# The first expert block's rows: picked from x on TensorE instead of gathered by DMA

### What is the reference?

```python
g_val, g_idx = lax.top_k(g_prob, 1)
...
e_val, e_idx = lax.top_k(in_group, MOE_TOPK)          # 2 of 4 experts in the group
e_w = jax.nn.softmax(e_val, axis=-1) * g_val
...
hid = silu(einsum('td,edf->tef', t, w1)) * einsum('td,edf->tef', t, w3)
out = einsum('tef,efd->td', hid * combine[..., None], w2)
```

### Which lines change?

For the first block, VectorE builds for each tile of 128 tokens a 128 x 128 matrix with 1/rms of the token where its slot is the column, and TensorE multiplies it into x: eight products of 512 columns, into banks 7 and 5. ScalarE and VectorE copy the halves into `yo[0]`, from which the first block is turned. The index products come behind them and the gathers start at the second block. The six filler products are gone, the gate copies of VectorE and the two exponentials of ScalarE change places, and the load of slot 4 in the second layer waits for the gather of the second block.

```diff
         R = xg[0].rearrange("p (n r) -> p n r", n=8)
+        first_rows = [xgT[1][:, c * NT:(c + 1) * NT, :] for c in range(2)]
         Bm = mv(8, NB)
...
                     sp.wait_ge(sem("n_tr.3"), count("n_tr.3", KD))
-                    sp.wait_ge(sem("gath1_0"), 16)
+                    sp.wait_ge(sem("gath1_1"), 16)
                     load_expert(1, 4, 4)
...
                                             bounds_check=SEQ - 1, oob_is_err=False).then_inc(sem(f"gath{l}_{b % 2}"), 16)
-                for b in range(RUNS):
+                for b in range(1, RUNS):
                     gather(b)
...
                 busy(1)
+                for tt in range(NT):
+                    pe.wait_ge(sem(f"d_sel.{l}"), count(f"d_sel.{l}", tt + 1))
+                    for hh in range(2):
+                        last = mm(bank[7 - 2 * hh][:], first_rows[0][:, tt, :], x[:, tt, hh * 512:(hh + 1) * 512], tt, NT)
+                        if tt == NT - 1:
+                            last.then_inc(sem(f"pe_sel.{l}"), 1)
                 for n in range(2 * NT):
...
                     par = b % 2
-                    pe.wait_ge(sem(f"gath{l}_{par}"), 16 * (b // 2) + 16)
+                    if b == 0:
+                        pe.wait_ge(sem(f"a_sel.{l}"), count(f"a_sel.{l}", 1))
+                        pe.wait_ge(sem(f"d_row.{l}"), count(f"d_row.{l}", 1))
+                    else:
+                        pe.wait_ge(sem(f"gath{l}_{par}"), 16 * ((b + 1) // 2))
+                    rows = yo[0] if b == 0 else xg[par]
                     for hh in range(2):
...
                             kk_ = hh * 4 + k
-                            last = pe.transpose(bank[hh][:, k * P:(k + 1) * P], xg[par][:, kk_:D:KD], ident[:])
+                            last = pe.transpose(bank[hh][:, k * P:(k + 1) * P], rows[:, kk_:D:KD], ident[:])
                         last.then_inc(sem(f"pe_t.{l}"), 1)
...
 
-                busy(6)
-                pe.wait_ge(sem(f"d_idx.{l}"), count(f"d_idx.{l}", 1))
                 turn_rows(0)
...
                 parts_out(2 + 2 * l, rt_parts, router_bank(l))
-                act.wait_ge(sem(f"d_g.{l}"), count(f"d_g.{l}", 1))
-                act.activation(gsh, gsh, ACT.Exp).then_inc(sem(f"a_r.{l}"), 1)
-                act.wait_ge(sem(f"d_e.{l}"), count(f"d_e.{l}", 1))
-                act.activation(g2, g2, ACT.Exp).then_inc(sem(f"a_r.{l}"), 1)
+                act.wait_ge(sem(f"pe_sel.{l}"), count(f"pe_sel.{l}", 1))
+                copy(yo[0][:, 0:512], bank[7][:]).then_inc(sem(f"a_sel.{l}"), 1)
 
...
 
-                act.wait_ge(sem(f"d_idx.{l}"), count(f"d_idx.{l}", 1))
                 turned(0)
+                act.wait_ge(sem(f"d_g.{l}"), count(f"d_g.{l}", 1))
+                act.activation(gsh, gsh, ACT.Exp).then_inc(sem(f"a_r.{l}"), 1)
+                act.wait_ge(sem(f"d_e.{l}"), count(f"d_e.{l}", 1))
+                act.activation(g2, g2, ACT.Exp).then_inc(sem(f"a_r.{l}"), 1)
                 gate_tanh(0)
...
                 red(slf, picked, ALU.add)
+                for tt in range(NT):
+                    for c in range(2):
+                        dve.tensor_scalar(first_rows[c][:, tt, :], iota[:], slf[:, c, tt:tt + 1], rstd[:, i, tt:tt + 1],
+                                          ALU.is_equal, ALU.mult)
+                    dve.drain()
+                    dve.tensor_tensor(first_rows[0][:, tt, :], first_rows[0][:, tt, :], first_rows[1][:, tt, :], ALU.add
+                                      ).then_inc(sem(f"d_sel.{l}"), 1)
                 ts_(nearest, slf, -0.5 * (P - 1), TO_BLOCK, ALU.add, ALU.add)
...
                                           ALU.is_equal, ALU.mult).then_inc(sem(f"d_r.{l}"), 1)
+                def turned(b):
+                    par = b % 2
+                    dve.wait_ge(sem(f"pe_t.{l}"), count(f"pe_t.{l}", b * 2 + 1))
+                    if due(b - 1):
+                        dve.wait_ge(sem(f"pe_h.{l}"), count(f"pe_h.{l}", b - 1))
+                    for k in range(4):
+                        dve.tensor_scalar(xgT[par][:, k, :], bank[0][:, k * P:(k + 1) * P], acol[:, i, k:k + 1],
+                                          modcol[:, 3 * i, k:k + 1], ALU.mult, ALU.add)
+                    dve.drain().then_inc(sem(f"t_ev0.{l}"), 1)
+
+                gate(i, (2, 3), gatebc)
                 dve.memset(xg[1], 0.0)
+                dve.wait_ge(sem(f"pe_sel.{l}"), count(f"pe_sel.{l}", 2))
+                dve.tensor_copy(yo[0][:, 512:], bank[5][:]).then_inc(sem(f"d_row.{l}"), 1)
                 dve.wait_ge(sem(f"pe_idx.{l}"), count(f"pe_idx.{l}", 1))
...
                 dve.drain().then_inc(sem(f"d_idx.{l}"), 1)
+                turned(0)
 
...
                 dve.drain().then_inc(sem(f"over_ids.{l}"), 1)
-                gate(i, (2, 3), gatebc)
-
-                def turned(b):
-                    par = b % 2
-                    dve.wait_ge(sem(f"pe_t.{l}"), count(f"pe_t.{l}", b * 2 + 1))
-                    if due(b - 1):
-                        dve.wait_ge(sem(f"pe_h.{l}"), count(f"pe_h.{l}", b - 1))
-                    for k in range(4):
-                        dve.tensor_scalar(xgT[par][:, k, :], bank[0][:, k * P:(k + 1) * P], acol[:, i, k:k + 1],
-                                          modcol[:, 3 * i, k:k + 1], ALU.mult, ALU.add)
-                    dve.drain().then_inc(sem(f"t_ev0.{l}"), 1)
 
...
 
-                turned(0)
                 hidden(0)
```

More of the change, by code:

```diff
@@ L82 @@
     "d_pick": 1, "pe_pick": 1, "a_pick": 1, "d_last": 1, "pe_sc": 2 * NT,
+    "d_sel": NT, "pe_sel": 2, "a_sel": 1, "d_row": 1,
     "yg_0": 32, "yg_1": 32, "yg_2": 32, "yg_3": 32,
@@ L100 @@
     "d_pick": ("d_v", 1), "pe_pick": ("pe_dt", 1), "a_pick": ("a_dt", 1), "d_last": ("d_a", 1), "pe_sc": ("pe_cs", 2),
+    "d_sel": ("d_cs", 1), "pe_sel": ("pe_par", 2), "a_sel": ("a_c", 2), "d_row": ("d_ada", 2),
     "out_stored": ("first_w", 48), "wq0_in": ("x_in", 16), "wkv0_in": ("sums_stored", 16),
```

### Where does the old version spend its time?

One profiled execution on the slowest core, in us unless ns is written; L12 is line 12 of the kernel. 1 busy time (PEld: TensorE's weight loads), 2 busy tenths in 40 slices (PEclk: granted clock), 3 DMA queues, 4 the chain that ended last, 5 costly groups with the idle time before them and its releaser, 6 DMA issues.

```text
span 1282.9 us, 15214 instructions
## 1 busy us (share of the span) xinstructions
PE 1195.9 (93%) x4951; PEld 640.1 (50%) x4951; DVE 660.9 (52%) x1418; ACT 377.5 (29%) x960; POOL 187.3 (15%) x281
## 2 busy tenths in 40 slices
PE   5999999999999999997999987998889998899997
PEld 3566656666656654444344433444554444444432
DVE  2368667677686764356322344158765425432235
ACT  2134444444444421030221113113264442122110
POOL 1012323232323230001000020101200000100002
PEclk9999999999999999997999998999999999899999
DMA  9940983716526334695899978000380006599995
GB/s 328 338 126 25 365 298 116 254 69 200 201 69 245 143 152 152 252 364 220 347 423 421 420 298 267 0 1 1 85 309 1 1 34 259 200 414 422 421 418 213
DMA packets 102425, 284.51 MB, mean 222 GB/s; under 512 B 18407, under 2 KB 51479, under 8 KB 86096
## 3 DMA queue, kind: packets, MB, share of 16 engines
q1 hardware_dynamic: 82816, 246.18, 51.1%
q10 hardware_dynamic: 13488, 21.52, 5.0%
q0 software_dynamic: 6048, 15.91, 3.5%
HBM read 270.76 MB, written 27.33 MB: 232 GB/s over the span
## 4 chain that ended last, share of the span: by engine, by line
PE 66%; issue 11%; DVE 9%; DMA 4%; ACT 3%; DVEq 3%; SPq 2%; POOL 1%; ACTq 0%; POOLq 0%
PE bank L752 53%; DMA wts<-in_moe_w 3%; PE bank L923 2%; DVE work L1790 2%; DMA work<-in_ada_w 1%; PE bank L1321 1%; PE bank L1101 1%; DVE wts L1790 1%; PE bank L1063 1%; SPq L467 1%; POOL work L742 1%; ACT xn L1741 1%; DVE xn L2394 1%; PE bank L1334 1%; ACT work L1407 1%
## 5 line engine op out<-in xcount | busy, mean ns | idle before, releaser
L752 PE MATMUL bank<-wts 128*128 128x512 f32 (+1 forms) x1312 | 458.6, 502 | 7.0 <-DVE x_res L2272 6.5
L752 PE MATMUL bank<-wts,work 128*128 128x512 f32 (+1 forms) x1088 | 378.2, 599 | 13.5 <-DVEq L2184 6.8
L752 PEld LDWEIGHTS bank<-wts 128*128 128x128 f32 x1312 | 245.3, 191 | 183.0 <-issue 167.9
L752 PEld LDWEIGHTS bank<-wts,work 128*128 128x128 f32 (+1 forms) x1088 | 147.6, 167 | 218.1 <-issue 204.2
L1790 DVE SCALAR_TENSOR_TENSOR work<-work,bank 128x256 f32<-128x256 f32 x58 | 24.3, 419 | 172.7 <-ACT work L1625 151.8
L752 PE MATMUL bank<-work 128*64 128x512 f32 (+2 forms) x336 | 105.1, 578 | 7.8 <-DVE work L2148 4.6
L1407 ACT ACTIVATE work<-bank 128x512 f32<-128x512 f32 (+2 forms) x122 | 63.6, 538 | 157.7 <-PE bank L752 114.8
L1790 DVE SCALAR_TENSOR_TENSOR work<-work 128x512 f32<-128x512 f32 (+5 forms) x123 | 94.1, 766 | 27.3 <-ACT work L1694 19.2
L1790 DVE SCALAR_TENSOR_TENSOR wts<-wts,cond 128x1024 f32<-128x1024 f32 x68 | 87.8, 1292 | 4.1
L1625 ACT ACTIVATE work<-bank 128x256 f32<-128x256 f32 x26 | 10.0, 384 | 227.9 <-PE bank L752 227.9
L712 POOL DMA_INDIRECT work<-xn_rows,work x26 | 26.1, 1004 | 261.4 <-PE bank L1101 217.0
(11 more groups left out here) (244 smaller groups left out, 1314.1 us busy)
## 6 DMA issues: line engine op xcount, KB each, us to landing
wts<-in_moe_w SPq DMA_DIRECT2D x90, 1024.0 KB, 22.8
wts<-in_ada_w SPq DMA_DIRECT2D x10, 4096.0 KB, 13.6
work<-in_moe_w SPq DMA_DIRECT2D x24, 1024.0 KB, 24.0
wts<-in_ssd_w_in SPq DMA_DIRECT2D x15, 1024.0 KB, 10.8
xn<-in_moe_w SPq DMA_DIRECT2D x12, 1024.0 KB, 15.7
slot_rows<-work ACTq DMA_DIRECT2D x24, 512.0 KB, 7.9
wts<-in_ssd_w_in SPq DMA_DIRECT2D x16, 512.0 KB, 12.1
work<-running_sums ACTq DMA_DIRECT2D x32, 256.0 KB, 3.9
```

Of the source, the lines that this page charges most:

```text
L752: return pe.matmul(out, lhsT, rhs, start=(k == 0), stop=(k == n - 1))
```

### How long did it take before?

| | before |
|---|---|
| time, median of 3 runs | 1287.15 us (1284.45 to 1289.9) |
| the profiled execution | 1284.68 us, span 1282.9 us |
| PE / DVE / ACT / POOL busy | 93% / 52% / 29% / 15% of the span |
| DMA in the slice 1090 to 1122 us | 200 GB/s |
| DMA in the four slices 1122 to 1251 us | 414, 422, 421, 418 GB/s |
| a row gather, issue to landing | 3.2 us shortest, 8.6 median, 10.0 longest |

### What did the forecast say?

One chain through VectorE and TensorE was taken to set the first expert block's start: 1 us gained to 2 lost per layer, plus 1 to 2 us for late slot-4 loads. Forecast 1287.5 us, no sum shown; 8 in 10 between 1282 and 1293.

### Did it help?

The edit hardly moved the run time (+0.38%).

The changed kernel takes 1291.72 us (median of 20 runs, 1288.55 to 1296.58) against 1287.07 us for the kernel before (20 runs): ratio 1.0038, 95% interval 1.0029 to 1.0048. It is slower by 4.65 us, 0.36% by the medians. The profiled execution took 1291.55 us, its span 1289.7 us.

The account below looks back on a forecast made before the run.

Parts of the forecast that it names:

- late load: Second layer: slot-4 loads start about 6 us later, take some 7.5 us, run into the end-bounding stream, adding about 1 to 2 us.
- VectorE's own chain: First layer: VectorE's steps from the slot numbers at 590.1 us allow the first block's turning to start at 601.3 us.
- Start of the first block: First block's turning, each layer: removing the filler saves what the new products cost, between 1 us gained and 2 us lost.
- The strongest rival: TensorE at 1.2 GHz through all sixteen records: both turnings 6 us later, 1301 us with the slot-4 load; no separate chance given.

### Why was the prediction right on the class (within 0.5%) and low on the time?

**The main cause.** The changed kernel is slower by 4.65 us mainly because the loads of one weight slot in the second layer (3 MB) start too late. They now wait for the second block's gather, and go out 5.3 us before the first up product of that layer ends, where it was 12.6 us. From that end on the weight stream fills the DMA engines (share 1.00, 412 to 418 GB/s) up to the last block, and what is left of the late load is added to it: 138.8 us in place of 135.2. Taking the wait away, with all else of the change kept, gave 135.0 us and 1287.03 us, a ratio of 1.0014 in place of 1.0038, so the late load is worth some 3 us of time. Making the same loads late in the kernel before, with nothing else of the change, gave 138.5 us and 1294.41 us (ratio 1.0057, more than its trace explains). The Trainium skill, "Trainium Kernel Development and Optimization", Key Constraints, says that DMAs issued from the SP, ACT and POOL queues all run on the same 16 DMA engines and interleave; the trace agrees, since the late load lengthened the stream by 3.5 us and did not run beside it.

**The class was right, with some luck.** Forecast was 1287.5 us, range 1282 to 1293, most likely within 0.5%; measured 1291.72 us and ratio 1.0038. The forecast's terms, 1 us gained to 2 lost in each layer and 1 to 2 us for a late load, add up to between 1 us gained and 6 lost. Their middle is 2.5 us lost, or 1289.7 us from the 1287.15 us known then; the 1287.5 us named lies 2 us below its own sum. The expert layers lost 2.8 us in the traces, near that middle, because two errors nearly cancel: the starts were taken 1.7 us too dear and the late load 2.0 us too cheap. (The terms given for VectorE's own chain add up to 601.1 us, not 601.3; nothing hangs on it.)

**Start of the first block: right.** The forecast was that the new products on TensorE cost what the filler products that they replace had cost, between 1 us gained and 2 lost in each layer. Measured: 0.1 us gained in the first layer (602.36 against 602.46 us), 0.6 in the second (14.2 against 14.8 us from the slot numbers to the first up product). The products took 9.45 us where 9.8 was assumed, and the index products took 1.86 us, the low end of the 1.8 to 3.5: their rows were ready, and the granted clock was 1.00 during them, where it had been 0.50 in the kernel before.

**The late load: right mechanism, too small.** The forecast was that these loads start 6 us later, need 7.5 us at 420 GB/s, run into the stream and cost 1 to 2 us. They start 6.7 us later, counted from the slot numbers (16.0 against 9.3 us), but cost 3.5 us. The mis-sized term is their duration. With 7.5 us, the old lead of 12.6 us has 5.1 us to spare, and a start 6.7 us later costs 1.6 us. But the DMA view of the kernel before (1090 to 1130 us; the last number is the time from issue to landing) has 6.6 us for the two up halves and 10.2 us for the down part:

```profile
xn<-in_moe_w SPq DMA_DIRECT2D x2, 1024.0 KB, 6.6
work<-in_moe_w SPq DMA_DIRECT2D x1, 1024.0 KB, 10.2
```

With 1.2 us of issue the loads needed about 11 us of lead. The old 12.6 us were enough: with 27.2 us, the wait taken away, the stream was only 0.2 us shorter. With 5.3 us over 5 us were left when the stream began, and 3.5 us of that showed. Why not more is not shown, nor why a lead of 3.5 us in the kernel before cost no more than one of 5.3 us. The bytes come nearer: 1.8 MB less was moved ahead of the stream, which is 4.2 us at its 418 GB/s.

**What the forecast did not have: attention.** It took everything between the two expert layers as unchanged. With the change in the first layer alone the kernel took 1288.69 us, ratio 1.0015 (1.0001 to 1.0029). In its trace the indexer and selection took 0.7 us longer (161.6 against 160.9 us), where short VectorE idle times fall on other instructions, and attention from its first output product on took 3.3 us longer (109.9 against 106.6 us), 1.6 us for each of two products at which TensorE falls to 1.2 GHz (granted clock 0.83 over the 10 us around each). Thirty-six small VectorE instructions (one-element fills) added to the first expert layer of the kernel before, with nothing else of the change, gave idle times on the same kinds of instruction, one such product, and ratio 1.0013 (1.0003 to 1.0023). Eighteen fills gave no such product and ratio 1.0010 (0.9996 to 1.0024); their trace lost its time ahead of the selection (3.7 us). This speaks for a cost of where the later instructions lie, and not of the selection work, but it does not prove it.

**The sum.** The spans of the two traces, one of each kernel, differ by 6.8 us: -0.1 and -0.6 us at the starts of the two expert layers, 0.3 ahead of the selection, 0.7 in it, 3.3 in attention, -0.3 behind attention and 3.5 in the stream. The medians differ by less, 4.65 us; the profiled run of the kernel before was one of its faster ones (1284.68 us). With the first layer's 0.15% (1.9 us) in place of the traces' figures ahead of the second expert layer, -0.6 + 3.5 + 1.9 is 4.8 us. That is nearer to 4.65 than the parts are known: the 0.15% may be 0.01 to 0.29%, and the change in the second layer alone cost 0.36% (0.21 to 0.50%), more than the 2.7 us that its trace shows.

**The strongest rival did not happen.** Forecast was 1301 us if TensorE stayed at 1.2 GHz through all sixteen product records (0.86 us each). It was at 1.2 GHz for about a third of them, estimated from 0.86 us a record at that clock and 0.43 us at 2.4 GHz: the mean record took 0.59 and 0.55 us in the two layers, against 0.61 for the filler.

**What stays open.** Why the clock falls at the attention product in some kernels and not in others, after the same 1.88 us of idleness, is not shown. It fell in the traces of the four kernels whose VectorE idle times lie on a maximum and then a 384-element replacement (the changed kernel, the same with the wait for the gather taken away, the change in the first layer alone, the kernel before with 36 fills), and in none of the other four, one trace each. The Trainium skill, "TensorE: Matmul & The Clock Gate", Part 1, says that the clock's activity window runs free and does not start with the kernel. By that the four and four could be chance; no run here tells.

### What carries over to other kernels?

Where a stage ends on a full DMA stream, send out ahead of the stream any load that can go: here a load held back by a wait cost 3.5 us at the far end of the stage, much of what had not landed when the stream began. When a change moves the event that a wait names, look at what else that wait holds back, and whether the load still needs it; here the loads wait for the stored rows as well, and without the wait for the gather the stream had its old length. When you size a lead time, look at issue-to-landing times in the profile beside bytes over rate: here bytes over rate gave a cost of 1.6 us, issue to landing over 5, and 3.5 was measured.

### What did the runs show of the hardware that was not expected?

- VectorE had idle times of 0.3 to 0.45 us with no releaser in the selection; 36 added fills moved them to earlier instructions of this untouched stage (a maximum at 858 us in place of a replacement at 867). In the kernel with 18 fills VectorE started an addition at 763.78 us, 1.44 us after the product that it waits for had ended.
- A single attention product at the lower clock, with the instructions behind it, cost 1.6 to 2.0 us (its eight records 2.81 us in place of 1.56), and two of them, 3.3 us, more than the change had moved in the expert layers' own path (0.1 and 0.6 us).
